# Weighted one-hots of the second index: written by GpSimd between its gathers instead of by VectorE

**Trace summary.** How to read it: one execution, slowest core, us unless ns; L and a number is a source line. 1 busy time by engine, 2 the same in 40 slices (tenths; PEclk the granted TensorE clock), 3 DMA queues, 4 the chain that set the end, 5 groups by cost and what they waited for, 6 DMA issues and landing times.

```text
span 3793.6 us, 66977 instructions
## 1 busy us (share of the span) xinstructions
PE 3578.4 (94%) x25154; PEld 3247.2 (86%) x25154; DVE 2943.3 (78%) x6574; ACT 1708.3 (45%) x3141; POOL 1017.8 (27%) x776
## 2 busy tenths in 40 slices
PE   8889999998999999999998999989989899999998
PEld 8878898898989888888897879989889898888877
DVE  6865559888989799998477645698798887999983
ACT  4422313765839433333444223248567493333332
POOL 3200331222324233333241014212223242333331
PEclk9997999999999999999999979999999999999999
DMA  3200237798898899999221002477979889999971
GB/s 126 62 3 2 76 111 239 250 321 294 285 340 272 316 371 366 364 365 325 74 84 45 3 16 78 131 245 262 327 274 309 306 294 331 366 366 362 361 276 59
DMA packets 511935, 858.83 MB, mean 226 GB/s; under 512 B 37600, under 2 KB 328960, under 8 KB 510592
## 3 DMA queue, kind: packets, MB, share of 16 engines
q1 hardware_dynamic: 312160, 430.30, 32.6%
q0 software_dynamic: 92416, 336.17, 25.4%
q10 hardware_dynamic: 107040, 88.10, 6.9%
HBM read 763.53 MB, written 90.89 MB: 225 GB/s over the span
## 4 chain that ended last, share of the span: by engine, by line
PE 76%; DVE 12%; DMA 6%; ACT 2%; issue 2%; DVEq 1%; POOL 1%; ACTq 0%
PE ps L1134 28%; PE ps L1063 10%; PE ps L725 10%; DMA expert_inputs<-m 6%; PE ps L731 5%; PE ps L1066 5%; PE ps L1100 5%; DVE m L2125 2%; PE ps L862 2%; PE ps L701 1%; DVE m L2136 1%; PE ps L746 1%; PE ps L872 1%; PE ps L875 1%; DVE m L2018 1%
## 5 line engine op out<-in xcount | busy, mean ns | idle before, releaser
L1134 PE MATMUL ps<-m,m 128*128 128x512 f32 x4608 | 1063.9, 393 | 7.8 <-DVE m L2192 7.8
L1134 PEld LDWEIGHTS ps<-m,m 128*128 128x128 f32 x4608 | 866.3, 188 | 205.2 <-issue 8.4
L1063 PE MATMUL ps<-m,m 128*128 128x384 f32 x4096 | 832.6, 345 | 19.5 <-ACT m L1442 19.0
L1063 PEld LDWEIGHTS ps<-m,m 128*128 128x128 f32 x4096 | 724.2, 192 | 27.5 <-ACT m L1442 25.9
L685 POOL DMA_INDIRECT m<-in_u,m x320 | 352.8, 1103 | 1010.7 <-DVE m L2136 863.0
L685 POOL DMA_INDIRECT m<-in_v,m x320 | 363.4, 1136 | 747.8 <-DVE ps L2204 549.3
L1530 ACT ACTIVATE m<-m 128x1024 fp32r<-128x1024 f32 x256 | 271.2, 1060 | 631.2 <-PE ps L1134 630.3
L1066 PE MATMUL ps<-m,m 128*128 128x384 f32 x2048 | 454.1, 343 | 58.3 <-DVE m L2125 57.8
L725 PE MATMUL ps<-m,m 128*128 128x272 f32 x3648 | 467.9, 289 | 6.1 <-ACT m L1207 4.6
L725 PEld LDWEIGHTS ps<-m,m 128*128 128x128 f32 x3648 | 460.0, 188 | 8.8 <-issue 5.0
L1435 ACT ACTIVATE m<-m 128x512 fp32r<-128x512 f32 x512 | 318.4, 624 | 270.8 <-PE ps L1066 211.3
(11 more groups left out here) (288 smaller groups left out, 4081.7 us busy)
## 6 DMA issues: line engine op xcount, KB each, us to landing
m<-in_ut SPq DMA_DIRECT2D x512, 256.0 KB, 5.4
m<-in_v SPq DMA_DIRECT2D x256, 512.0 KB, 6.0
expert_inputs<-m ACTq DMA_DIRECT2D x256, 192.0 KB, 4.4
m<-expert_inputs SPq DMA_DIRECT2D x256, 192.0 KB, 6.1
gate_matrix<-m ACTq DMA_DIRECT2D x32, 1024.0 KB, 13.3
m<-gate_matrix SPq DMA_DIRECT2D x256, 128.0 KB, 5.0
m<-in_w_in SPq DMA_DIRECT2D x44, 512.0 KB, 3.8
m<-in_wq SPq DMA_DIRECT2D x32, 512.0 KB, 3.9
```

The source lines that it names most:

```text
L1063: mm(ps[:, j, 0:DT], uh[j][:, k, :], x_[:, k, :], start=(k == 0 and x_ is xh), stop=False)
L1134: last = mm(ps[:, 2 * t + a, :], lhs[s][:, t * BLK:(t + 1) * BLK], rhs[s][:, a * 512:(a + 1) * 512], start=(n + w == 0), stop=(n == NK - 1 ...
```

**Starting point.**

| what | value |
|---|---|
| median of 3 runs | 3805.39 us (3804.46 to 3811.76) |
| the profiled execution, its own time | 3795.37 us |
| span of its trace | 3793.6 us, mean granted TensorE clock 0.971 |
| TensorE matmul busy | 3578.4 us, 94% of the span |
| VectorE busy | 2943.3 us, 78% |
| ScalarE busy | 1708.3 us, 45% |
| GpSimd busy | 1017.8 us, 27% |
| `hot` on VectorE (line 2147), whole kernel | 768 instructions, 212.3 us busy, 57.7 us idle just before them |
| dot products on VectorE (line 2136), whole kernel | 256 instructions, 306.8 us |
| gathers of `u` issued by GpSimd (line 685) | 320 instructions, 352.8 us |

**Task.**

```
q = (xb @ wq).reshape(PEER_BLOCK, PEER_HEADS, 2, PEER_HALF)
s = jnp.einsum('thsc,hskc->thsk', q, keys)
top_s, top_i = lax.top_k(s, PEER_TOPK)
...
e = (i1 * N_KEYS + i2).reshape(PEER_BLOCK, PEER_HEADS * PEER_TOPK)
gate = jax.nn.softmax(best_s, axis=-1).reshape(PEER_BLOCK, PEER_HEADS * PEER_TOPK)
hid = jnp.einsum('td,tkd->tk', xb, jnp.take(u, e, axis=0))
wgt = gate * jax.nn.gelu(hid)
return jnp.einsum('tk,tkd->td', wgt, jnp.take(v, e, axis=0))
```

**Patch.** The function `hot` moves from the VectorE program to the GpSimd program, with the same operation, buffers and semaphores. GpSimd, which issued the gathers of the layer in one plain loop, now follows the pairs of the first pass: in each half of a pair of a gate stage it first writes the two groups of one-hots of that half, and then issues the gathers up to five ahead of the dot products of that half.

```diff
-                for d in range(2 * DOTS):
+                def hot(b, g):
+                    i = (L * NB + b) * GB + g
+                    s = g % 2
+                    if g == 0:
+                        pool.wait_ge(selT_out, L * NB + b + 1)
+                    if i > 1:
+                        pool.wait_ge(gmat_done, i - 1)
+                    for j in range(GT):
+                        t = g * GT + j
+                        last = nc.gpsimd.tensor_scalar(oneB[:, s, j, :], iota, sel[:, 2, t:t + 1], sel[:, 0, t:t + 1],
+                                                       ALU.is_equal, ALU.mult)
+                    last.then_inc(hot_ready, 1)
+
+                asked = 0
+                for pair in range(PAIRS_U):
+                    b, i = place(pair)
+                    first, end = dots_of(pair)
+                    for half, upto in enumerate(((first + end) // 2, end)):
+                        if b is not None and i >= ROUTE_PAIRS:
+                            hot(b, 4 * (i - ROUTE_PAIRS) + 2 * half)
+                            hot(b, 4 * (i - ROUTE_PAIRS) + 2 * half + 1)
+                        for d in range(asked, upto + NUG):
+                            row(d)
+                        asked = upto + NUG
+                for d in range(asked, 2 * DOTS):
                     row(d)
...
-                def hot(b, g):
...
-                        dve.wait_ge(selT_out, L * NB + b + 1)
...
-                        dve.wait_ge(gmat_done, i - 1)
...
-                        last = ts(oneB[:, s, j, :], iota, sel[:, 2, t:t + 1], sel[:, 0, t:t + 1], ALU.is_equal, ALU.mult)
...
-                    if is_hot:
-                        hot(b, 4 * (i - ROUTE_PAIRS))
-                        hot(b, 4 * (i - ROUTE_PAIRS) + 1)
...
-                    if is_hot:
-                        hot(b, 4 * (i - ROUTE_PAIRS) + 2)
-                        hot(b, 4 * (i - ROUTE_PAIRS) + 3)
```

More of the change, by code:

```diff
@@ L2136, in weigh_row @@
                     nc.vector.tensor_tensor_reduce(row, row, other, 1.0, 0.0, ALU.mult, ALU.add, at).then_inc(row_used, 1)
-                def hot(b, g):
-                    i = (L * NB + b) * GB + g
-                    s = g % 2
-                    if g == 0:
-                        dve.wait_ge(selT_out, L * NB + b + 1)
-                    if i > 1:
-                        dve.wait_ge(gmat_done, i - 1)
-                    for j in range(GT):
-                        t = g * GT + j
-                        last = ts(oneB[:, s, j, :], iota, sel[:, 2, t:t + 1], sel[:, 0, t:t + 1], ALU.is_equal, ALU.mult)
-                    last.then_inc(hot_ready, 1)
                 for pair in range(PAIRS_U):
-                    b, i = place(pair)
                     first, end = dots_of(pair)
@@ L2154, in _ @@
                     early_steps, late_steps = STEPS.get(pair, ([], []))
-                    is_hot = b is not None and i >= ROUTE_PAIRS
                     low_u(2 * pair)
```

**Effect.** New time over old: 1.0899, so slower.

| what | before | after |
|---|---|---|
| median | 3804.93 us (4 runs) | 4148.22 us (4141.43 to 4151.61, 4 runs) |
| ratio | | 1.0899, 95% interval 1.0879 to 1.0918 |
| span of the profiled execution | 3793.6 us | 4144.0 us |
| GpSimd busy | 1017.8 us | 1710.7 us |
| VectorE busy | 2943.3 us | 2763.9 us |

A forecast was written before the change was run, and what follows sets the result against it. ScalarE's unchanged work was taken to hold about 6.3 us per block; at most 6 us of VectorE waits removed and GpSimd's additions fitting gave a gain of 0 to 6 us, taken as 2: 3803 us, range 3788 to 3845.

The forecast's parts named there:

- 128 instructions of about 0.42 us, 54 us per stage, which fits: Gate stages: GpSimd's added one-hots take 54 us per stage, against 68 us free in the second and 57 in the third.
- the strongest way to the other side: GpSimd's instruction takes 0.55 us, GpSimd becomes the limit at 103 to 110 us per stage, kernel about 3839 us; slower 0.35.
- the range: Whole kernel: 3788 to 3845 us.
- tightly in the third: Third gate stage: 54 us of one-hots fit into 57 us free, where gathers take longer, 40.39 us for 31.
- ScalarE sets the pace: Gate stages: ScalarE's work per block of u is untouched, so the pace of about 6.3 us per block stays.
- TensorE's gate products wait most for ScalarE's one-hots: Gate stages: ScalarE's next one-hots are what TensorE's gate products wait for most.
- VectorE was not the limit: Gate stages: VectorE isn't the limit; in the second it stood idle 9.4 us waiting for TensorE's gate products.
- its work was worth nearly nothing in these stages: Removed 35.3 us of VectorE work per stage, nearly all off the path; at most 6 us gained over six stages.
- five buffers in hand: Gate stages: the gathers on GpSimd have five buffers in hand, said where the added one-hots were judged to fit.

**Why the prediction was wrong.**

The main cause: GpSimd needs 0.78 us for the instruction that VectorE did in 0.34 us, so with eight of them and two gathers per block of `u` it needs about 9 us where a block had taken 6.3 us, and it became the limit of all six gate stages (the stages in which the gate matrices are made, three per layer). With every second group put back on VectorE alone, the first two stages of a layer returned from 143 to 145 us to 99, and the kernel from 4148.22 to 3842.18 us.

- The step that failed is the term "128 instructions of about 0.42 us, 54 us per stage, which fits" into the 57 to 68 us that GpSimd had free. It measured 780 ns when undisturbed and 848 ns in the mean of the second stage, where VectorE's subtractions of two tensors in SBUF hold up a third of them: 128 x 0.848 is 108.5 us. The free time was put too high as well, since the gathers' issue gaps, 7 to 8 us per stage, were not counted. The 0.42 us came from a straight line through GpSimd's two-tensor subtractions of 384 and 1024 columns, whose intercept is only 0.12 us; it was called perhaps too high, because those read two tensors. But a subtraction of two tensors is no bound for a comparison and a product with two per-token values. With other forms of the instruction in single stages it took 593 ns without the product, 641 ns with constants for the per-token values (and 65 ns of idle time before each), and 572 ns for half of the columns. By the two widths about 0.36 us is left that no column pays for (an estimate), three times that intercept.
- What the prediction named as the strongest way to the other side, a dearer instruction that makes GpSimd the limit, is what happened; only its price of 0.55 us was short. With 0.78 us and the gathers' gaps the same sum of one-hots, gathers and gaps gives 128 x 0.78 + 33 + 8, about 141 us for the first two stages, where 143 to 145 were measured. Each 0.1 us beyond the point at which GpSimd fills the stage costs 128 x 6 x 0.1, about 77 us for the kernel; the range allowed for none of this steepness.
- That the load fits "tightly in the third" stage: the third stage did suffer more, 170 us against 144. The longer gathers there were the sign (in the kernel before, 16 of that stage's 32 took 1.68 us beside a dot product and a subtraction, the other 16 took 0.94 us), and the prediction took them as a fixed sum instead of asking what held them up. VectorE's dot products of the decode tokens read both operands from SBUF, and a GpSimd instruction that meets two of them and a subtraction back to back took 3.1 us. With one operand of these dot products read from PSUM, and nothing else changed, the third stage fell to 146 us and the kernel to 4084.66 us, so this is 47 us by the stages and 64 us by the medians, of the 343 us lost. The Trainium skill, in "SBUF — State Buffer", section "SBUF: two separate sides", says that VectorE and GpSimd share a pair of SBUF ports under an exclusive lock: of a VectorE operation with two SBUF inputs and a GpSimd operation that reads SBUF, the one that comes second waits. The trace agrees in that GpSimd's instruction, begun within such a subtraction, took 3121 ns against 780; that the ports are the reason no run here shows.
- That ScalarE sets the pace, and that TensorE's gate products wait most for ScalarE's one-hots, the trace before doesn't bear out. Of their 28.6 us of idle time in the whole kernel it puts 9.4 us on VectorE, 19.2 us on nothing that it shows, and none on ScalarE, and its chain of waits through the second stage runs on TensorE alone. The outcome doesn't hang on this, as the pace itself, 6.3 us per block, was right.
- That VectorE was not the limit, and that its work was worth nearly nothing in these stages, was right: with half of the one-hots on each engine, VectorE was busy for 77 us instead of 89 to 90 in the first two stages, and these still took 99.0 and 99.3 us.
- That the gathers have "five buffers in hand" was no help, since the queue that issues them was full: VectorE waited 76.4 us for gathers in the kernel as changed, where it had waited 2.3 us.

**What to carry to other kernels.**

Work moved off an engine that isn't the limit can win nothing, while the engine that takes it may become one; ahead of such a move, compare the load per turn of the loop on the new engine with the pace that the true limit sets, and ask by how much the unit price may be off before the sum tips. Price an instruction from one of the same kind (operation, number of scalars, width), not from a line through another kind, and where none is in the trace, give the range the price of being wrong by a factor of two. Rows in which an instruction of the new engine takes longer beside certain instructions of its neighbour (here gathers of 1.3 us in the mean instead of 1.0) say that the two get in each other's way, and the moved work will meet that too.

**What the runs showed of the hardware.**

- GpSimd's `tensor_scalar` on 128 x 128 f32 with two per-partition values took 780 ns, 2.3 times VectorE's 342 ns. Its columns cost 3.3 ns each (782 against 572 ns for 64 columns), more than the 2.35 ns of a two-tensor subtraction (2530 ns for 1024 columns, 1026 ns for 384). The Trainium skill, in "GPSIMD Engine Reference", section "4.1 Engine selection", calls operations of one input roughly line-rate on GpSimd; by these numbers that doesn't hold for this form.
- Where TensorE waited for GpSimd, its clock was lower too: the mean granted clock, a mix of 2.4 GHz (1.00) and 1.2 GHz, was 1.00 in the three stages of layer one before and 0.88, 0.93 and 0.81 in those after, the lowest where the gate products had waited longest (50.8 us), and a 128 x 384 product took 422 ns there instead of 353. It didn't add to the time as far as the trace shows, since GpSimd was idle there only for its own issue gaps.
- GpSimd's work is held up by VectorE's instructions with two operands in SBUF: beside two dot products and a subtraction of this kind a one-hot took 3.1 to 3.4 us instead of 0.78 (14 of 14), and in the kernel before an indirect DMA took GpSimd 1.68 us instead of 0.94 (16 of 16). With one operand of the dot products in PSUM, no one-hot took more than 1.354 us.
